# Modulation loads on GpSimd's queue, modulation sums spread among the feed-forward tiles

**Profile.** How to read it: one execution, slowest core, us unless ns; L and a number is a source line. 1 busy time by engine, 2 the same in 40 slices (tenths; PEclk the granted TensorE clock), 3 DMA queues, 4 the chain that set the end, 5 groups by cost and what they waited for, 6 DMA issues and landing times.

```text
span 2531.3 us, 33848 instructions
## 1 busy us (share of the span) xinstructions
PE 2433.8 (96%) x11563; PEld 1493.3 (59%) x11563; DVE 1436.1 (57%) x2831; ACT 872.5 (34%) x1385; POOL 1052.2 (42%) x727
## 2 busy tenths in 40 slices
PE   8999999998887988999999999999999999999999
PEld 6887777666765866544554444444444456666665
DVE  4422455356456464643595898222222289999998
ACT  3312223232212123222313555544445443333332
POOL 0001111010000002000188888888888356578886
PEclk9999799999998989999999999999999999999999
DMA  6330100255435251294244666766667799999998
GB/s 198 67 69 9 43 14 8 75 167 156 121 114 136 84 165 50 67 345 154 82 84 80 150 150 152 155 153 150 150 151 153 223 342 392 370 364 370 367 372 289
DMA packets 443845, 426.51 MB, mean 168 GB/s; under 512 B 104808, under 2 KB 359912, under 8 KB 443632
## 3 DMA queue, kind: packets, MB, share of 16 engines
q1 hardware_dynamic: 365936, 358.01, 44.4%
q0 software_dynamic: 77824, 67.41, 12.1%
HBM read 364.28 MB, written 61.05 MB: 168 GB/s over the span
## 4 chain that ended last, share of the span: by engine, by line
PE 84%; DVE 8%; DMA 3%; ACT 3%; issue 2%; SPq 1%; POOL 0%; DVEq 0%; ACTq 0%; POOLq 0%
PE psum L1476 9%; PE psum L1477 9%; PE psum L1478 9%; PE psum L1500 7%; PE psum L1501 7%; PE psum L1499 7%; PE psum L1251 6%; PE psum L896 5%; PE psum L1457 4%; DMA low<-in_w_up 3%; DVE arena L2227 3%; PE psum L1208 2%; PE psum L1210 2%; PE psum L1209 2%; PE psum L1111 1%
## 5 line engine op out<-in xcount | busy, mean ns | idle before, releaser
L793 POOL DMA_INDIRECT dense_gates<-arena x384 | 607.9, 1583 | 151.7 <-issue 116.7
L1476 PE MATMUL psum<-arena 128*128 128x512 bf16 x1024 | 389.4, 380 | 0.0
L1478 PE MATMUL psum<-arena 128*128 128x512 bf16 x1024 | 387.2, 378 | 0.0
L1477 PE MATMUL psum<-arena 128*128 128x512 bf16 x1024 | 386.6, 378 | 0.0
L2517 DVE TENSOR_TENSOR arena<-arena,psum 128x1024 bf16<-128x1024 f32 x124 | 151.5, 1221 | 352.0 <-ACT psum L1846 351.3
L1499 PE MATMUL psum<-arena,low 128*128 128x384 bf16 x1024 | 333.8, 326 | 0.0
L1501 PE MATMUL psum<-arena,low 128*128 128x384 bf16 x1024 | 333.8, 326 | 0.0
L1500 PE MATMUL psum<-arena,low 128*128 128x384 bf16 x1024 | 333.8, 326 | 0.0
L773 POOL TENSOR_TENSOR arena<-arena 128x512 f32<-128x512 f32 x25 | 31.6, 1282 | 710.3 <-ACT arena L1750 440.2
L1208 PE MATMUL psum<-split 128*128 128x512 f32 x528 | 217.5, 412 | 59.7 <-DVE split L2202 35.0
L1862 ACT ACTIVATE low<-low 128x1024 bf16<-128x1024 f32 x128 | 135.3, 1057 | 296.0 <-PE psum L1501 272.5
(11 more groups left out here) (375 smaller groups left out, 3907.2 us busy)
## 6 DMA issues: line engine op xcount, KB each, us to landing
arena<-in_uT SPq DMA_DIRECT2D x128, 512.0 KB, 4.5
low<-in_v SPq DMA_DIRECT2D x128, 512.0 KB, 5.4
gelu_spill<-cst SPq DMA_DIRECT2D x128, 256.0 KB, 3.3
arena<-in_ada_w SPq DMA_DIRECT2D x12, 2048.0 KB, 8.1
dense_gates<-arena SPq DMA_DIRECT2D x4, 6144.0 KB, 39.9
arena<-gelu_spill SPq DMA_DIRECT2D x128, 192.0 KB, 5.6
arena<-dense_gates SPq DMA_DIRECT2D x128, 192.0 KB, 6.9
low<-in_w_in SPq DMA_DIRECT2D x20, 1024.0 KB, 7.2
```

What stands on the lines that cost most here:

```text
L793: pool.indirect_dma_start(gate_cells, bass.IndirectOffsetOnAxis(ap=cell_of[:, n:n + 1], axis=0), gate_of[:, n:n + 1], None, compute_op=ALU ...
L1476: mm(psum[:, bank, :], hi[:, c, :], h2hi[:, c, :], start=c == 0, stop=False)
L1477: mm(psum[:, bank, :], hi[:, c, :], h2lo[:, c, :], start=False, stop=False)
L1478: last = mm(psum[:, bank, :], lo[:, c, :], h2hi[:, c, :], start=False, stop=c == DC - 1)
```

**Old kernel.**

- median of 3 runs: 2531.97 us (2531.41 to 2532.28)
- profiled execution: 2533.1 us
- span of the profile: 2531.3 us
- TensorE busy: 2433.8 us, 96%
- VectorE busy: 1436.1 us, 57%
- ScalarE busy: 872.5 us, 34%
- GpSimd busy: 1052.2 us, 42%
- granted TensorE clock, mean: 0.977

**Reference program.**

```python
h = h + swiglu(rmsnorm(h, ffn_norm_w), w_gate, w_up, w_down)   # 512 tokens, 1024 -> 2816 -> 1024
...
c_act = jax.nn.silu(c)
mod = c_act @ ada_w + ada_b          # (1024) @ (1024, 6144)
shift1, scale1, gate1, shift2, scale2, gate2 = jnp.split(mod, 6, axis=-1)
ang = positions[..., None] * inv_freq   # then cos and sin
```

**Patch.** SyncE no longer issues the twelve loads of the modulation weights; GpSimd does, the first two after the mixing stage and each later one as soon as its buffer is summed. VectorE's modulation work becomes a generator: one operation at a time, two after a gate tile, one after an up tile, four after an output tile of the first two parts, and what is left after the last output tile of the second part. The angle tables move from the columns 9 and 11 to the output tiles of the first part. ScalarE rounds the weights of three tiles ahead before its own work on a tile, except at the last up tile of a part, and there VectorE makes the inner column's low part before the low half of the weights.

```diff
--- before.py
+++ after.py
@@ -572,18 +572,6 @@
                 if k:
                     sp.wait_ge(S["x_t"], STEPS)
                 fill(F_OUT + k, halves(F_OUT + k, wo[:, :, k * 512:(k + 1) * 512]), "g_lvE", len(ITEMS))
-            aw = io["ada_w"].rearrange("(c p) n -> p c n", p=P)
-
-            def load_ada(k):
-
-                if k >= 2:
-                    sp.wait_ge(S["mod_acc"], k - 1)
-                sp.dma_start(ada[k % 2][:, :, :], aw[:, :, k * MOD_W:(k + 1) * MOD_W]).then_inc(S[f"ada_in{k % 2}"], 16)
-
-            sp.wait_ge(S["x_oc"], STEPS)
-            sp.wait_ge(S["g_on"], NT)
-            for k in range(2):
-                load_ada(k)
             wg = io["w_gate"].rearrange("(c p) n -> p c n", p=P)
             wu = io["w_up"].rearrange("(c p) n -> p c n", p=P)
 
@@ -602,20 +590,11 @@
                     src = {"g": wg, "u": wu}[what][:, :, cols] if what != "down" else wd[:, PARTS_F[q][0]:PARTS_F[q][1], cols]
                     sp.dma_start(raw[e % RAWS][:, j, 0:n], src).then_inc(S[f"landed{e % RAWS}"], 16)
 
-            n_ada = 2
             for e in range(len(ITEMS_F) // 2):
                 what, q, k = ITEMS_F[2 * e]
-                if what == "g" and k % 2 and 3 <= k and n_ada < 11:
-                    load_ada(n_ada)
-                    n_ada += 1
-                elif what == "down" and q == 2 and k == 0:
-                    load_ada(n_ada)
-                    n_ada += 1
                 load_raw(e)
-                if what == "g" and k == 10:
+                if what == "g" and k == 2:
                     sp.dma_start(posi.bitcast(I32), io["positions"].rearrange("(o t) -> o t", o=1).to_broadcast([P, SEC])).then_inc(S["table_in"], 16)
-            assert n_ada == MODS * P // MOD_W
-
             w2 = io["w_in2"].rearrange("(c p) n -> p c n", p=P)
             fill(F_Q2, halves(F_Q2, w2[:, :, 0:512]), "fw_lo", len(ITEMS_F))
             fill(F_KV2, halves(F_KV2, w2[:, :, 512:768], 256), "fw_lo", len(ITEMS_F))
@@ -772,8 +751,21 @@
                 n_sum += 1
                 pool.tensor_tensor(sq[c], sq[c - 1], sq[c], ALU.add).then_inc(S["sq_sum"], 1)
 
+            aw = io["ada_w"].rearrange("(c p) n -> p c n", p=P)
+
+            def load_ada(k):
+
+                pool.dma_start(ada[k % 2][:, :, :], aw[:, :, k * MOD_W:(k + 1) * MOD_W]).then_inc(S[f"ada_in{k % 2}"], 16)
+
+            pool.wait_ge(S["x_oc"], STEPS)
+            pool.wait_ge(S["g_on"], NT)
+            for k in range(2):
+                load_ada(k)
             for c in range(1, DC - 1):
                 add_square([sqf[:, i, :] for i in range(DC)], c, "sq_ready", DC + c + 1)
+            for k in range(2, MODS * P // MOD_W):
+                pool.wait_ge(S["mod_acc"], k - 1)
+                load_ada(k)
             for c in range(1, DC - 1):
                 add_square([u2[:, i, :] for i in range(DC)], c, "sq_ready", 2 * DC + c + 1, 2)
                 add_square([sq1[:, i, :] for i in range(DC)], c, "sq1_ready", c + 1, 2)
@@ -1708,7 +1700,13 @@
             std(1, [psum[:, 6, :]], SEC)
             split_high(2)
 
+            def ends_part(what, q, k):
+                return what == "u" and k == PARTS_F[q][1] - 1
+
             for i, (what, q, k) in enumerate(ITEMS_F):
+                ahead = i + SPLITS
+                if ahead < len(ITEMS_F) and not ends_part(what, q, k):
+                    split_high(ahead)
                 if what == "g":
                     act.wait_ge(S["ffn_hid"], 3 * k + 1)
                     f_(sil[:, k % 2, :], sil[:, k % 2, :], ACT.Silu).then_inc(S["ffn_sil"], 1)
@@ -1719,8 +1717,8 @@
                         act.wait_ge(S["tab"], 1)
                         f_(sinT, sinT, ACT.Sin).then_inc(S["tab"], 1)
                         f_(cosT, cosT, ACT.Sin).then_inc(S["tab"], 1)
-                if i + SPLITS < len(ITEMS_F):
-                    split_high(i + SPLITS)
+                if ends_part(what, q, k):
+                    split_high(ahead)
 
             def squares2(ready):
                 for c in range(DC):
@@ -2219,25 +2217,30 @@
             settle(dve.reciprocal(rstd[:, 0, 0:SEC], rstd[:, 0, 0:SEC]))
             split_low(2)
 
-            def mod_tile(k):
-                dve.wait_ge(S[f"ada_in{k % 2}"], 16 * (k // 2 + 1))
-                out = macc
-                settle(dve.tensor_scalar(out, ada[k % 2][:, 0, :], cact[:, 0:1], None, ALU.mult))
-                for c in range(1, DC):
-                    ins = stt(out, ada[k % 2][:, c, :], cact[:, c:c + 1], out, ALU.mult, ALU.add)
-                    if c < DC - 1:
-                        settle(ins)
-                ins.then_inc(S["mod_acc"], 1)
-                dve.wait_ge(S["mod_acc"], k + 1)
-                settle(dve.transpose(turned, out))
-                settle(dve.tensor_reduce(modq[:, k * MOD_W // Q:(k + 1) * MOD_W // Q],
-                                         turned.rearrange("p (b i) -> p b i", i=Q), AX, ALU.add))
-                if k == 0:
-                    settle(dve.tensor_reduce(fold[:, 0:Q], const("ident").rearrange("p (q j) -> p j q", j=Q), AX, ALU.add))
-                    settle(dve.tensor_copy(fold[:, Q:P].rearrange("p (r j) -> p r j", j=Q),
-                                           fold[:, 0:Q].unsqueeze(1).to_broadcast([P, P // Q - 1, Q])))
-                if k == MODS * P // MOD_W - 1:
-                    dve.engine_nop().then_inc(S["mod_acc"], 1)
+            def mod_work():
+
+                for k in range(MODS * P // MOD_W):
+                    dve.wait_ge(S[f"ada_in{k % 2}"], 16 * (k // 2 + 1))
+                    settle(dve.tensor_scalar(macc, ada[k % 2][:, 0, :], cact[:, 0:1], None, ALU.mult))
+                    yield
+                    for c in range(1, DC):
+                        ins = stt(macc, ada[k % 2][:, c, :], cact[:, c:c + 1], macc, ALU.mult, ALU.add)
+                        if c < DC - 1:
+                            settle(ins)
+                            yield
+                    ins.then_inc(S["mod_acc"], 1)
+                    dve.wait_ge(S["mod_acc"], k + 1)
+                    yield
+                    settle(dve.transpose(turned, macc))
+                    yield
+                    settle(dve.tensor_reduce(modq[:, k * MOD_W // Q:(k + 1) * MOD_W // Q],
+                                             turned.rearrange("p (b i) -> p b i", i=Q), AX, ALU.add))
+                    if k == 0:
+                        settle(dve.tensor_reduce(fold[:, 0:Q], const("ident").rearrange("p (q j) -> p j q", j=Q), AX, ALU.add))
+                        settle(dve.tensor_copy(fold[:, Q:P].rearrange("p (r j) -> p r j", j=Q),
+                                               fold[:, 0:Q].unsqueeze(1).to_broadcast([P, P // Q - 1, Q])))
+                    yield
+                dve.engine_nop().then_inc(S["mod_acc"], 1)
 
             def angles():
                 dve.wait_ge(S["table_in"], 48 + 16 * LATER)
@@ -2264,12 +2267,20 @@
 
             dve.wait_ge(S["col_sq"], 2)
             norm = rstd[:, 0, 0:SEC]
+            steps = mod_work()
+
+            def hidden_low(k, q):
+
+                dve.wait_ge(S["ffn_sil"], DC + 2 * k + 2)
+                dve.tensor_tensor(hid_lo[:, k - PARTS_F[q][0], :], hraw[:, k % 2, :], hid_hi[:, k - PARTS_F[q][0], :],
+                                  ALU.subtract).then_inc(S["ffn_hid"], 1)
+
             for i, (what, q, k) in enumerate(ITEMS_F):
+                last = what == "u" and k == PARTS_F[q][1] - 1
+                dve.wait_ge(S["ffn_ps"], i + 1)
                 if what == "g":
-                    dve.wait_ge(S["ffn_ps"], i + 1)
                     dve.tensor_tensor(sil[:, k % 2, :], psum[:, k % 2, :], norm, ALU.mult).then_inc(S["ffn_hid"], 1)
                 elif what == "u":
-                    dve.wait_ge(S["ffn_ps"], i + 1)
                     dve.wait_ge(S["ffn_sil"], DC + 2 * k + 1)
                     settle(dve.tensor_tensor(hraw[:, k % 2, :], sil[:, k % 2, :], psum[:, 2 + k % 2, :], ALU.mult))
                     dve.tensor_tensor(hraw[:, k % 2, :], hraw[:, k % 2, :], norm, ALU.mult).then_inc(S["ffn_hid"], 1)
@@ -2280,20 +2291,23 @@
                             part = slice(r * Q, (r + 1) * Q)
                             settle(dve.tensor_tensor(mod[part, :], psum[part, 7, 0:MODS * P // Q].rearrange(
                                 "p (k r) -> p r k", r=P // Q)[:, r, :], mod_b[part, :], ALU.add))
+                if last:
+                    hidden_low(k, q)
                 if i + SPLITS < len(ITEMS_F):
                     split_low(i + SPLITS)
-                if what == "u":
-                    dve.wait_ge(S["ffn_sil"], DC + 2 * k + 2)
-                    dve.tensor_tensor(hid_lo[:, k - PARTS_F[q][0], :], hraw[:, k % 2, :], hid_hi[:, k - PARTS_F[q][0], :],
-                                      ALU.subtract).then_inc(S["ffn_hid"], 1)
-                    if k % 2 == 0 or k == FC - 1:
-                        mod_tile((k + 1) // 2)
-                    elif k == 9:
```

(18 more changed lines are left out.)

**Forecast.** TensorE, not kept fed, bounds the feed-forward stage. 61 us of gaps and about 20 of 32 us of low clock removed, 10 put back: 71 us less, 2461 us, range 2446 to 2486.

**After the run.** Run time went down by 3.6%.

The changed kernel took 2442.77 us (median of 4 runs, 2436.71 to 2444.30) against 2532.12 us before: 89.4 us less, ratio 0.9643, 95% interval 0.9625 to 0.9660. The profiled execution has a span of 2439.5 us, a granted clock of 0.991 (0.977 before) and TensorE busy 98% of it (96%).

What follows compares the result with a forecast made beforehand.

Steps and rivals of the forecast that it cites:

- What bounds the stage: Feed-forward stage: TensorE bounds it but is not kept fed; 449 us taken against 356 needed, 61 of them gaps.
- The clock: Feed-forward stage: estimated 32 us lost to matmuls at the lower clock after each gap; about 20 us removed.
- What is put back: Output tiles and modulation loads: 5 us for full VectorE with angle tables, 5 us for GpSimd's loads.
- the slower kernel of 2545 us: GpSimd's 2 MB loads arrive late, VectorE stands more than 9 us at each of ten tiles; slower 0.03.
- The mechanism of the repeated gap: Every second column: modulation block holds VectorE, SyncE holds weight loads until its sum; 35.0 us of gaps, 15 times.
- The part ends: Last column's low part comes behind modulation tile and weight split: 24.6 us, 3 times; after, some 3 us, gap closes.

Runs made afterwards that it cites:

- the first four experiments: Change with loads on SyncE 2490.61 us; before with loads on GpSimd 2495.91; change with old ScalarE and part-end orders 2455.74; before with weight pair loaded first 2502.51.

**Why the prediction was right in direction and too small.**

The prediction gave 2461 us, 71 us less than before, in a range of 2446 to 2486; the kernel took 2442.8 us, 89.4 less, and lies 3 us below that range.

- **What bounds the stage: right.** TensorE stood idle for 60.6 of 449 us in the feed-forward stage, and was to be fed. Idle time there fell to 0.8 us, so 60 us of the gain are gaps, as the sum had them.
- **The clock: mis-sized.** The prediction held 32 us to be lost to the lower clock after gaps, and counted on 20 back. TensorE's busy time for the same matmuls fell from 388.4 to 362.2 us: 26 us came back, 6 more than counted. The 32 were themselves too many, since they took a matmul for 0.223 us where the stage after shows 0.227 at granted clock 1.00; what failed is the count of 20 of them, because all that the clock held came back. After an 8.7 us stand the matmuls had run 0.43 us apart and then 0.23; with almost no gaps left there was nothing to recover from, and the stage's mean granted clock went from 0.93 to 1.00.
- **What is put back: the step that failed.** 10 us were set aside, 5 for VectorE being full at the output tiles with the angle tables among them, 5 for GpSimd's loads. Together they cost 0.7 us. VectorE was as full as forecast, busy for 39.9 of the 44 us from 621 to 665 us, but TensorE waited only once in the whole stage, 0.7 us at 649.8 us, behind the first angle table. GpSimd took 0.884 us to issue 2 MB, the loads landed 9.4 us (median) after issue against 8.1 from SyncE, and neither VectorE nor another engine of the stage waited for one, so the slower kernel of 2545 us that the prediction named, with VectorE standing for late loads, did not come either. These 10, the 6 of the clock and 3 us outside the stage, less 1 us for the gaps (61 counted, 60 measured), are the 18 us between 71 and 89. Where the 3 us outside the stage come from was not looked into.
- **The mechanism of the repeated gap: right but incomplete.** The prediction blamed the block of ten operations that holds VectorE, and the weight loads held behind SyncE's wait for it. The block alone does not make the gaps: with every block in place and only orders changed, 0.4 us of gaps were left ahead of the split products, and 3.4 us ahead of the matmul that folds the sums. The loads are a real part: with one order of SyncE changed, the next weight pair ahead of the modulation tile, the kernel took 2502.5 us, 30 less; with the loads on GpSimd alone 2495.9 us, 37 less. But in both 37.7 us of gaps stayed. The prediction reckoned VectorE's work alone (7.5 us per column); what ran was VectorE and ScalarE in turn, because ScalarE rounded the next weights only after the Silu that waits for VectorE: with a block, 24.05 us for two columns that TensorE does in 21.8.
- **The part ends: right in size, and only partly for the reason given.** 24.6 us of gaps went to nothing. The low part came 2.8 us after VectorE began on the last up tile, as the 3 us forecast. But taking the block away is not what closes the gap: with the change in place and only ScalarE's order and the order at the part ends put back, 7.9 us stayed and the kernel took 2455.7 us, 13 more than the change, since VectorE came late to the last column. With the blocks kept and the orders changed, 0.4 us stayed.

The main cause of the 89 us: the chain of VectorE and ScalarE, with the weight loads held behind SyncE's wait, took 28.8 us for two columns (read in the first part), against 21.8 us of matmuls, and three times a part end waited for it. Changing only the orders of instructions in SyncE's, ScalarE's and VectorE's streams, with the blocks and the queue of before, gave 2449.6 us, 83 of the 89 us. Of these, SyncE's order alone gave 30, so ScalarE's order and the part ends together 53; what each of the two is worth alone was not run.

Neither the second queue nor the single operations are needed for that gain, but each piece can stand in for another. Single operations close the same gaps as ScalarE's order: from loads on GpSimd alone, adding them (and the new places of the tables) gave 40 us (2495.9 to 2455.7), adding the orders (and those places) 45 (to 2451.2), and both 53 (to 2442.8). The queue could not be dropped by itself at the places tried: with the change, but the modulation loads issued by SyncE at ten places in its list, each behind its wait, the kernel took 2490.6 us, since SyncE stood in that wait and ScalarE waited 81.7 and 48.1 us for up and output weights. What single operations add when the orders are right is some 7 us: the last block no longer stands between the last up tile and the matmul that folds the sums (3.4 us of wait), and the clock has one gap less.

Each engine's and SyncE's stream being in order is what makes an order worth 83 us. The Trainium skill ("PSUM — Partial Sum Buffer", section "Engine vs sequencer instructions") states that the queues of ScalarE, VectorE and GpSimd are strictly first in, first out. The traces agree: with the old order, in the kernel with the loads alone moved to GpSimd, a rounding of weights began only when the Silu written ahead of it, of which it needs nothing, had ended (0.63 us from 575.86, then the rounding from 576.50 us); in the kernel after, where it is written first, it began as soon as TensorE had released its buffer (at 611.12 us, with the Silu behind it at 612.09).

**What to carry to other kernels.**

When two engines hand work to each other, add up the round trip over one period and not the busy time of each: with the loads alone moved to GpSimd VectorE was busy for 252.6 of the stage's 417.5 us, 60%, and the round of VectorE and ScalarE with one block still took 24 us for 21.8 us of matmuls. In each engine's list, write the work that prepares a later tile ahead of the work that waits for this tile's slowest step, and put no load that is needed soon behind a wait for a buffer that is needed late. Gaps on TensorE cost more than their length: 60 us of gaps carried 26 us of lower clock with them.

**What was not expected.**

- GpSimd issued 2 MB in 0.884 us of its own time (median of twelve), and nothing on TensorE, VectorE or ScalarE waited for it. The load took 1.3 us longer to land than from SyncE (9.4 and 8.1 us); in the four kernels that issue it from GpSimd the median lies between 8.6 and 9.4 us, and in the four that issue it from SyncE between 8.0 and 8.2.
- The stage began anywhere between 522.2 and 531.2 us in the profiles of the eight kernels, though nothing ahead of it but the issuer of two loads was changed, and in two of them not even that; the cause stays open. A single span can thus differ by up to 9 us for reasons outside the change, so the medians and the length of the stage are what is compared here. The change's own runs spread over 7.6 us, those of before beside them over 1.2, but seven more runs of before, taken beside the first four experiments, over 10.3.
- VectorE's busy time in the stage was the same to 3 us in the fastest and the slowest kernel (249.7 and 252.4), while the time differed by 89.
